# Group B attention: an item's value products in front of the next item's probability transposes

## The chip, the cores and the metric

The kernel runs on one core of a Trainium2 chip. The metric is the device time of one execution in microseconds (us). A core has a matmul engine (TensorE, PE in the profile; its weight loads are listed as PEld), a vector engine (VectorE, DVE), a scalar engine (ScalarE, ACT), GpSimd (POOL) and a queue that starts transfers (SyncE, SP). Each engine works through its own list of instructions in order; they meet only at semaphores, on which an engine waits until another has counted far enough.

## What is computed

Two layers of an encoder over 1024 tokens of width 1024, in float32. Each layer is: RMSNorm; one projection to the queries, keys and values of two groups of heads; group A (8 query heads, 2 key heads, sliding window, a learned sink per head); group B (8 heads, each chunk of 64 tokens attends to itself and the 8 chunks before it, with a learned bias by relative distance); an output projection; a gated MLP with a short convolution; and a gated per-layer input. The change lies in group B:

```python
def chunked_relpos_attention(q, k, v, q_gain, k_gain, rel_table):
    q = rmsnorm(q, q_gain)
    k = rmsnorm(k, k_gain)
    ...
    scores = jnp.einsum('bcqhd,bclhd->bchql', qc, kb).astype(jnp.float32) * (HEAD_DIM ** -0.5)
    ...
    scores = scores + bias[None, None]
    scores = jnp.where(valid, scores, NEG_INF)
    probs = jax.nn.softmax(scores, axis=-1)
    out = jnp.einsum('bchql,bclhd->bcqhd', probs.astype(v.dtype), vb)
```

## The kernel before

The attention stage of a layer runs group B and then group A. Its unit of work is an item: 128 query rows (row tile t, 0 to 7) of one head, so group B has 64 items a layer, numbered n = 8 * head + t. An item of group B sees up to five key tiles of 128 (one for t = 0, two for t = 1, and so on, five from t = 4). It goes through these steps, each on one engine:

- `score(n)` on PE (line 2210): query times keys into a PSUM bank pair; two products of up to 512 columns, or four of 320 where there are five key tiles. Two bank pairs are used in turn.
- `add_bias(n)` on DVE (line 1618): adds the bias, writes the scores to SBUF and keeps the row maximum.
- `exp(n)` on ACT (line 1115): the exponential, with the row sum. Two buffers in turn.
- `transpose_p(n)` on PE (line 2240): one transpose for each key tile, into bank 4, and bank 5 for the fifth. There is one such place only, so an item's transposes overwrite those of the item before.
- `copy_p(n)`: ACT (line 1135) copies the first four tiles from PSUM to SBUF, DVE (line 1638) the fifth. Two buffers in turn.
- `values(n)` on PE (line 2259): transposed probabilities, as weights, times values; two products a key tile in the profile, into a bank of the head.
- After the last item of a head, `finish` on DVE (line 1655 and after) divides by the row sums.

`depth("B")` sets how far the steps run ahead of one another: score three items ahead of values, exp two, transposes one. In the pass for item n PE does score(n + 3), transpose_p(n + 1), values(n) and then, in the passes of t = 0, 1 and 2, transposes of the next heads' queries and keys (`fill`, line 2184), which ACT (line 1097) and DVE (line 1593) take up. In the same pass ACT does the fills of the pass before, exp(n + 2) and copy_p(n + 1), DVE the fills of the pass before, add_bias(n + 3) and copy_p(n + 1).

Both transpose_p(n + 1) and values(n) call `copied(n)`, which waits for the ACT copy of item n and, from t = 4 on, for the DVE copy:

```python
pe.wait_ge(s_pt_act, L * PT_ACT + i * ic + (ibase + n + 1))
if n % TT >= 4:
    pe.wait_ge(s_pt_dve, L * PT_DVE + i * 8
               + (ibase // 2 + n // TT * 4 + n % TT - 3))
```

Group A uses the same function with pairs of items (`span` is 2) and other depths. PE's list calls the function for the first two heads of group B, in a loop for the next ones, for the last two, and then for group A. In the last head of group B the first scores of group A stand between the last transposes and the value products (the call with "lead").

Of the kernel before, what the change touches and what calls it, by code (L numbers as in the profile page):

```python
# [167 lines left out]
def window(kind, t):  # L168

    if kind == "B":  # L170
        return P * min(5, t + 1), 0
    return (WIN_A, HD) if t else (P, P)


def key_tiles(kind, t):

    if kind == "B":
        return [(j, max(0, t - 4) + j) for j in range(min(5, t + 1))]
    return [(0, t - 1), (1, t)] if t else [(1, 0)]
# [13 lines left out]
def fill_number(kind, head):  # L193

    return sum(len(fills(kind, x)) for x in range(head))


def fills_behind(kind, heads, n):


    t = n % TT
    if kind == "B":
        return [(n // TT + 1, f) for f in {0: (0, 1), 1: (2,), 2: (3,)}.get(t, ())]
    head = n // TT + 2
    return [(head, f) for f in {2: (0,), 4: (1,), 6: (2, 3)}.get(t, ()) if head < heads and f < len(fills(kind, head))]


def kv(kind, head):

    return head % 2 if kind == "B" else head // A_GROUP % 2  # L210


def depth(kind):


    return (2, 1, 3, 2, 1, 1) if kind == "B" else (4, 4, 4, 4, 2, 2)


def trunk(nc, x, p_cols, w_qkv, w_o, w_up, w_down, w_gate, w_proj, norm_cols, conv_cols,
# [6 lines left out]
    with ctx:  # L226
# [262 lines left out]
        def score_bank(kind, n):  # L489
            if kind == "A":  # L490
                return ps[:, n // 2 % 2, n % 2 * 256:n % 2 * 256 + 256]
            return psf[:, n % 2 * 1024:n % 2 * 1024 + 1024]
# [10 lines left out]
        def buffer(x, kind, n):  # L503

            if kind == "B":
                return x[:, n % 2, :]
            return x[:, :, :].rearrange("p b n -> p (b n)")[:, n % 4 * 256:n % 4 * 256 + 256]
# [110 lines left out]
        def settled(eng):  # L618


            eng.sem_inc(passed[eng], 1)
# [1391 lines left out]
        def _(pe):  # L2013
# [5 lines left out]
            with pe.Fori(0, DEPTH) as L:  # L2019
# [136 lines left out]
                def attend(kind, heads, i, ibase, ic, fbase, fc, first, last, part=None):  # L2156
                    n_items = heads * TT
                    n_s, n_t, lead_s, _, lead_t, span = depth(kind)

                    def within(first_item):  # L2160

                        return [n for n in range(first_item, first_item + span) if n < n_items or not last]
# [25 lines left out]
                    def item(n):  # L2188
                        return L * ITEMS + i * ic + (ibase + n + 1)

                    def score(n):
                        t, hd = n % TT, n // TT
                        if t == 0:

                            own = 2 if kind == "B" and first and hd == 0 else 4 if kind == "B" or hd == 0 else 2
                            pe.wait_ge(s_fill_low, L * FILLS + i * fc + (fbase + fill_number(kind, hd) + own))
                        if t == 4 and kind == "B" and first and hd == 0:
                            pe.wait_ge(s_fill_low, L * FILLS + i * fc + (fbase + 4))
                        if kind == "B" and (n >= n_s or not first):

                            pe.wait_ge(s_scores_biased, item(n - n_s))
                        if kind == "A" and n % 2 == 0 and n >= n_s:
                            pe.wait_ge(s_scores_biased, item(n + 1 - n_s))
                        keys, _ = window(kind, t)
                        k0 = (t + 1) * P - keys
                        w = keys if keys <= HALF else keys // 2
                        for c in range(0, keys, w):
                            at = c // w * HALF
                            for part in range(2):
                                done = nc.tensor.matmul(score_bank(kind, n)[:, at:at + w],  # L2210
                                                        qs[:, hd % 2, t * P:(t + 1) * P],
                                                        ks[:, kv(kind, hd), part, k0 + c:k0 + c + w],
                                                        start=part == 0, stop=part == 1)
                        done.then_inc(s_scores_ready, 1)

                    def copied(n):

                        if kind == "A":
                            if n // 2 % 2:
                                pe.wait_ge(s_pt_act, L * PT_ACT + (B_ITEMS + n // 4 + 1))  # L2220
                            else:
                                pe.wait_ge(s_pt_dve, L * PT_DVE + (B_HEADS * 4 + n // 4 + 1))
                            return
# [5 lines that stand above are left out]
                    def transpose_p(n):  # L2229
                        pe.wait_ge(s_p_ready, item(n))  # L2230
                        if kind == "B" and first and n == 0:
                            pe.wait_ge(s_fill_low, L * FILLS + 3)
                        if n >= n_t or not first:
                            copied(n - n_t)
                        if kind == "B" and n % TT == 4:

                            pe.wait_ge(s_fill_low, L * FILLS + i * fc + (fbase + fill_number(kind, n // TT + 1) + 3))
                        for j, _ in key_tiles(kind, n % TT):
                            c = j * P + pt_bank(kind, n) * HALF + (n % 2 * 256 if kind == "A" else 0)
                            done = nc.tensor.transpose(psf[:, c:c + P],  # L2240
                                                       buffer(probs, kind, n)[:, j * P:(j + 1) * P], ident[:, :])
                        done.then_inc(s_pt_full, 1)

                    def values(n):
                        t, hd = n % TT, n // TT
                        copied(n)
                        if kind == "B" and t == 0:

                            pe.wait_ge(s_vn_ready, L * B_HEADS + i * 2 + (ibase // TT + hd + 1))
                        elif t == 0:  # L2250

                            pe.wait_ge(s_head_done, L * 16 + (B_HEADS + hd + 1))
                        tiles = key_tiles(kind, t)
                        for j, kt in tiles:
                            if kind == "B":
                                v = v_nat[:, kv(kind, hd), kt, :]
                            else:
                                v = qkv[:, kt, A_V + hd // A_GROUP * HD:A_V + (hd // A_GROUP + 1) * HD]
                            done = nc.tensor.matmul(ps[:, 6 + hd % 2, t * HD:(t + 1) * HD],  # L2259
                                                    buffer(probsT, kind, n)[:, j * P:(j + 1) * P], v,  # L2260
                                                    start=j == tiles[0][0], stop=j == tiles[-1][0])
                        done.then_inc(s_pv_done, 1)
# [16 lines left out]
                    for n in range(0, n_items, span):  # L2279
                        t, hd = n % TT, n // TT  # L2280
                        for m in within(n + lead_s):
                            score(m)
                        for m in within(n + lead_t):
                            transpose_p(m)
                        if kind == "B" and last and n == n_items - 2:

                            pe.wait_ge(s_scores_biased, item(n_items - 1))
                            settled(pe)
                            attend("A", A_HEADS, 0, B_ITEMS, 0, B_FILLS, 0, True, True, "lead")
                        for m in range(n, n + span):  # L2290
                            values(m)

                        for x in fills_behind(kind, heads, n):
                            fill(*x)

                attend("B", 2, 0, 0, 0, 0, 0, True, False)
                with pe.Fori(0, B_HEADS // 2 - 2) as i:
                    attend("B", 2, i, 2 * TT, 2 * TT, 8, 8, False, False)
                attend("B", 2, 0, B_ITEMS - 2 * TT, 0, B_FILLS - 8, 0, False, True)
                attend("A", A_HEADS, 0, B_ITEMS, 0, B_FILLS, 0, True, True)  # L2300

# [230 lines left out]
```

## Time and profile before

| | |
|---|---|
| median of 3 runs | 2551.97 us (2551.85 to 2552.51) |
| profiled execution | 2552.51 us, its span 2550.7 us |
| mean granted TensorE clock | 0.999 of full speed |
| PE busy | 2511.9 us (98% of the span) |
| DVE, ACT, POOL busy | 1377.1, 1307.5, 1015.8 us |
| DMA, mean over the span | 88 GB/s |

Busy times come from one profiled execution. A row of the timeline gives the start, the duration, the engine, the line, the operation with its output and inputs, and how many instructions of a kind were merged into it; in brackets stands the idle time before it and the engine and line whose signal ended it. The duration of a row of PE runs to the modelled end of its last matmul, which overlaps the start of the next row. A row of PEld gives the weight loads, which run ahead of their matmuls.

### The profile page before, as it was taken

To read this page: it belongs to the slowest core of one execution; us is meant where nothing else is said; L and a number is where in the kernel's file an instruction comes from. 1 tells how busy PE (TensorE), PEld (TensorE's weight loads), DVE (VectorE), ACT (ScalarE), POOL (GpSimd) and SP (SyncE) were. 2 spreads that over 40 slices of the span, in tenths; PEclk is the share of its full clock that TensorE was granted. 3 is DMA by queue.
4 is the path that set the end of the run, shared out by engine and by line. 5 is a ranking of instruction groups with operands and counts; after the bars stand their busy time and mean duration, and the time that the engine had idled before them with its cause. 6 is when DMAs were issued, how large, how long until landed. Compare 5 with 4: busy or idle time off the path is not lost.

```text
span 2550.7 us, 41875 instructions
## 1 busy us (share of the span) xinstructions
PE 2511.9 (98%) x13328; PEld 2189.9 (86%) x13328; DVE 1377.1 (54%) x2073; ACT 1307.5 (51%) x2190; POOL 1015.8 (40%) x749
## 2 busy tenths in 40 slices
PE   8999999999999999999999999999999999999999
PEld 7999998877888888888899999988788888888887
DVE  3114666176566568873241146752766566687733
ACT  4335776175555554344353367753755555543342
POOL 3354221238787760001124452201388788500011
PEclk9999999999999999999999999999999999999999
DMA  4111000323333348431111110003232332584312
GB/s 157 49 49 38 22 12 10 99 67 104 98 107 107 95 152 298 137 110 42 38 45 43 50 36 28 2 18 106 67 108 83 118 107 88 175 285 128 100 50 83
DMA packets 179770, 223.85 MB, mean 88 GB/s; under 512 B 7952, under 2 KB 110736, under 8 KB 179632
## 3 DMA queue, kind: packets, MB, share of 16 engines
q1 hardware_dynamic: 179040, 219.66, 27.0%
q0 software_dynamic: 592, 2.46, 0.3%
q8 instruction: 74, 1.21, 0.2%
q14 instruction: 64, 0.52, 0.1%
HBM read 169.08 MB, written 55.36 MB: 88 GB/s over the span
## 4 chain that ended last, share of the span: by engine, by line
PE 89%; issue 4%; ACT 3%; DVE 3%; POOL 1%; DMA 0%; ACTq 0%; DVEq 0%; SPq 0%; POOLq 0%
PE ps L2049 10%; PE ps L2050 10%; PE ps L2051 10%; PE ps L2414 10%; PE ps L2417 10%; PE ps L2416 10%; PE ps L2438 5%; PE ps L2439 5%; PE ps L2440 5%; PE ps L2259 5%; PE ps L2240 2%; PE ps L2210 2%; ACT probs L1115 1%; PE ps L2184 1%; PE ps L2088 1%
## 5 line engine op out<-in xcount | busy, mean ns | idle before, releaser
L824 POOL TENSOR_TENSOR w_hl<-w_raw,w_hl 128x1024 fp32r<-128x1024 f32 x84 | 201.0, 2393 | 1009.1 <-ACT w_hl L999 1009.1
L2049 PE MATMUL ps<-w_hl,xT 128*128 128x384 f32 (+1 forms) x1280 | 459.2, 359 | 1.2 <-DVE xT L1525 1.1
L2051 PE MATMUL ps<-w_hl,xT 128*128 128x384 f32 (+1 forms) x1280 | 456.1, 356 | 0.0
L2050 PE MATMUL ps<-w_hl,xT 128*128 128x384 f32 (+1 forms) x1280 | 456.0, 356 | 0.0
L999 ACT ACTIVATE w_hl<-w_raw 128x1024 fp32r<-128x1024 f32 x84 | 89.1, 1061 | 424.7 <-PE ps L2051 398.5
L2049 PEld LDWEIGHTS ps<-w_hl,xT 128*128 128x128 f32 x1280 | 240.3, 188 | 22.4 <-DVE xT L1525 2.8
L2051 PEld LDWEIGHTS ps<-w_hl,xT 128*128 128x128 f32 x1280 | 240.3, 188 | 20.3
L2050 PEld LDWEIGHTS ps<-w_hl,xT 128*128 128x128 f32 x1280 | 240.4, 188 | 18.9
L1542 DVE TENSOR_REDUCE q_sum<-sq 128x384 f32 x80 | 44.2, 553 | 272.4 <-ACT sq L1055 272.4
L1857 DVE SCALAR_TENSOR_TENSOR ps<-c_up,ccols,ps 128x1023 f32<-128x1023 f32 x84 | 107.8, 1284 | 151.5 <-ACT ps L1309 151.5
L1115 ACT ACTIVATE probs<-scores,neg_max 128x192 f32<-128x192 f32 (+5 forms) x256 | 144.3, 565 | 36.2 <-DVE neg_max L1618 35.6
L2438 PE MATMUL ps<-bd_two,ad 128*128 128x512 f32 x392 | 152.6, 389 | 0.0
L2440 PE MATMUL ps<-bd_two,ad 128*128 128x512 f32 x392 | 152.5, 389 | 0.0
L2439 PE MATMUL ps<-bd_two,ad 128*128 128x512 f32 x392 | 152.5, 389 | 0.0
L1836 DVE TENSOR_TENSOR c_up<-ps,kept 128x512 f32<-128x512 f32 x126 | 86.6, 689 | 115.4 <-ACT kept L1268 60.0
L1344 ACT ACTIVATE ad<-ad_raw 128x1024 fp32r<-128x1024 f32 x84 | 82.8, 986 | 108.6 <-DMA ad_raw<-v_rows 105.8
L2414 PE MATMUL ps<-x_four,ring_three 128*128 128x512 f32 x336 | 131.4, 391 | 3.7 <-POOL ring_three L936 3.7
L2414 PE MATMUL ps<-x_four,ring_four 128*128 128x512 f32 x336 | 131.2, 390 | 1.7 <-ACT kept L1268 1.5
L2210 PE MATMUL ps<-ks,qs 128*128 128x320 f32 (+5 forms) x640 | 130.9, 319 | 1.5 <-DVE neg_max L1618 1.5
L2417 PE MATMUL ps<-x_four,ring_three 128*128 128x512 f32 x336 | 130.8, 389 | 0.0
L2417 PE MATMUL ps<-x_four,ring_four 128*128 128x512 f32 x336 | 130.8, 389 | 0.0
L2416 PE MATMUL ps<-x_four,ring_three 128*128 128x512 f32 x336 | 130.7, 389 | 0.0
(271 smaller groups left out, 6249.3 us busy)
## 6 DMA issues: line engine op xcount, KB each, us to landing
ad_raw<-v_rows SPq DMA_DIRECT2D x70, 512.0 KB, 3.7
raw_a<-in_w_up SPq DMA_DIRECT2D x44, 512.0 KB, 4.9
raw_g<-in_w_up SPq DMA_DIRECT2D x44, 512.0 KB, 5.3
v_rows<-c_up SPq DMA_DIRECT2D x22, 1024.0 KB, 4.4
w_raw<-in_w_qkv SPq DMA_DIRECT2D x48, 384.0 KB, 3.2
wd_main<-in_w_down SPq DMA_DIRECT2D x30, 512.0 KB, 8.1
v_rows<-hc_g SPq DMA_DIRECT2D x22, 512.0 KB, 5.0
w_raw<-in_w_o SPq DMA_DIRECT2D x16, 512.0 KB, 3.3
```

Of the source, the lines that this page charges most:

```text
L824: nc.gpsimd.tensor_tensor(w_hl[:, slot % 2, 1, :], w_raw[:, slot % 2, :], w_hl[:, slot % 2, 0, :].bitcast(F), ALU.subtract) \
L1115: nc.scalar.activation(buffer(probs, kind, n)[:, c0:c0 + keys], buffer(scores, kind, n)[:, c0:c0 + keys], ACT.Exp, bias=neg_max[:, hp, t:t ...
L2049: nc.tensor.matmul(dst, lhs[:, k, 0, cols], wh, start=first, stop=False)
L2050: nc.tensor.matmul(dst, lhs[:, k, 0, cols], wl, start=False, stop=False)
L2051: return nc.tensor.matmul(dst, lhs[:, k, 1, cols], wh, start=False, stop=last)
L2210: done = nc.tensor.matmul(score_bank(kind, n)[:, at:at + w], qs[:, hd % 2, t * P:(t + 1) * P], ks[:, kv(kind, hd), part, k0 + c:k0 + c + w ...
L2414: nc.tensor.matmul(dst, wh, xs[:, 0, k], stop=False, skip_group_check=True, start=k == 0 and (q in (1, 2, 5) or (v, q) == (UNITS - 1, 4)))
L2416: nc.tensor.matmul(dst, wh, xs[:, 1, k], start=False, stop=False, skip_group_check=True)
L2417: mm = nc.tensor.matmul(dst, wl, xs[:, 0, k], start=False, stop=k == 3, skip_group_check=True)
L2438: nc.tensor.matmul(d_bank(n, t), xh[:, e, cols], wh[:, e], start=k == 0 and e == 0, stop=False)
L2439: nc.tensor.matmul(d_bank(n, t), xh[:, e, cols], wl[:, e], start=False, stop=False)
L2440: mm = nc.tensor.matmul(d_bank(n, t), xl[:, e, cols], wh[:, e], start=False, stop=k == STEPS_OF - 1)
```

## The change

On PE's list, group B's `values(n)` is called in front of `transpose_p(n + 1)` instead of behind it. For group A the order stays as it was, under a condition. No other engine's list is changed.

```diff
                         for m in within(n + lead_s):
                             score(m)
+                        if kind == "B":
+                            values(n)
                         for m in within(n + lead_t):
                             transpose_p(m)
                         if kind == "B" and last and n == n_items - 2:
...
                             attend("A", A_HEADS, 0, B_ITEMS, 0, B_FILLS, 0, True, True, "lead")
-                        for m in range(n, n + span):
-                            values(m)
+                        if kind == "A":
+                            for m in range(n, n + span):
+                                values(m)
 
                         for x in fills_behind(kind, heads, n):
                             fill(*x)
```

## Rows read from the trace of the kernel before

**Rows 1.** The page: busy times, and the chain that ended last, by engine.
```profile
PE 2511.9 (98%) x13328; PEld 2189.9 (86%) x13328; DVE 1377.1 (54%) x2073; ACT 1307.5 (51%) x2190; POOL 1015.8 (40%) x749
...
PE 89%; issue 4%; ACT 3%; DVE 3%; POOL 1%; DMA 0%; ACTq 0%; DVEq 0%; SPq 0%; POOLq 0%
```

**Rows 2.** Busy time by stretch: group B, first and second layer; start of group A.
```profile
core 0: us, PE busy (x) PEld busy (x) DVE busy (x) ACT busy (x) POOL busy (x), PEclk, DMA share, GB/s
228.00:354.00 126.00, 124.95 (x1042) 120.00 (x1043) 79.02 (x214) 98.40 (x231) 36.31 (x25) 1.00 0.07 19
1494.00:1620.00 126.00, 124.74 (x1039) 119.83 (x1039) 79.32 (x216) 98.20 (x230) 36.63 (x25) 1.00 0.07 19
354.00:400.00 46.00, 44.04 (x378) 40.70 (x376) 37.24 (x122) 35.15 (x113) 13.77 (x7) 1.00 0.04 13
```

**Rows 3.** Line 2240, waits (us, times): whole span, then 226 to 356 us.
```profile
  DVE probsT L1638: 6.1, 16
  ACT probs L1115: 5.8, 23
...
  DVE probsT L1638: 3.0, 8
```

**Rows 4.** Timeline of one head: T(5) to T(0) of the next.
```profile
315.25 0.29 DVE L1638 COPY probsT<-ps 128x128 f32<-128x128 f32 x1
315.59 0.53 PEld L2240 LDWEIGHTS ps<-ident,probs 128*128 128x128 f32 x5 [0.38 <-DVE probsT L1638]
315.59 0.77 PE L2240 MATMUL ps<-ident,probs 128*128 128x128 f32 x5
...
316.39 0.60 ACT L1135 ACTIVATE probsT<-ps 128x512 f32<-128x512 f32 x1
...
317.20 0.30 PEld L2210 LDWEIGHTS ps<-ks,qs 128*128 128x128 f32 x2
...
317.45 0.53 PEld L2240 LDWEIGHTS ps<-ident,probs 128*128 128x128 f32 x5
...
319.31 0.57 PEld L2240 LDWEIGHTS ps<-ident,probs 128*128 128x128 f32 x5
...
321.25 0.14 PEld L2240 LDWEIGHTS ps<-ident,probs 128*128 128x128 f32 x1
```

**Rows 5.** Timeline of the same head before that: T(3) to the bias add.
```profile
311.20 0.60 PE L2240 MATMUL ps<-ident,probs 128*128 128x128 f32 x4
...
311.63 0.78 PE L2259 MATMUL ps<-v_nat,probsT 128*128 128x64 f32 x6
...
312.25 0.61 PE L2184 MATMUL ps<-ident,q_nat 128*128 128x128 f32 x4
312.30 0.58 ACT L1135 ACTIVATE probsT<-ps 128x512 f32<-128x512 f32 x1
...
314.50 0.83 DVE L1618 CUSTOM_DVE_ANT_0 scores<-ps,bias 128x640 f32<-128x640 f32 x1
```

**Rows 6.** Timeline of the last head of the first layer.
```profile
347.04 0.53 PEld L2240 LDWEIGHTS ps<-ident,probs 128*128 128x128 f32 x5 [0.37 <-DVE probsT L1638]
...
347.54 1.20 PEld L2259 LDWEIGHTS ps<-v_nat,probsT 128*128 128x128 f32 x10
...
348.60 0.59 PEld L2240 LDWEIGHTS ps<-ident,probs 128*128 128x128 f32 x5
...
349.46 0.60 ACT L1135 ACTIVATE probsT<-ps 128x512 f32<-128x512 f32 x1 [0.21 <-PE ps L2240]
```

**Rows 7.** Timeline, copies and the weight loads that waited for them, two places.
```profile
228.34 0.26 ACT L1135 ACTIVATE probsT<-ps 128x128 f32<-128x128 f32 x1
...
228.65 0.20 PEld L2240 LDWEIGHTS ps<-ident,probs 128*128 128x128 f32 x2 [0.50 <-ACT probsT L1135]
...
363.91 0.56 DVE L1638 COPY probsT<-ps 128x384 f32<-128x384 f32 x1
...
364.60 0.74 PEld L2259 LDWEIGHTS ps<-qkv,probsT 128*128 128x128 f32 x6 [0.57 <-issue]
```

## The prediction

> **What bounds the kernel now.** I read the busy times and the chain that ended last first [rows 1]: the matmul engine (PE) is busy 98% of the span and carries 89% of the chain, so time added between two of its instructions is added to the end unless something later takes it back. The change touches one stage, so I took that stage by itself: group B runs from about 228 to 354 us in the first layer and from 1494 to 1620 in the second, 126 us each, with PE busy 124.95 and 124.74 us of it [rows 2]. PE sets the pace there too; ACT is busy 98.4 of the 126 (78%) and DVE 79.0 (63%). Then I asked what the probability transposes of line 2240 wait for [rows 3]: 6.1 us of waits on the vector engine's copy of line 1638, 16 times, that is 0.38 us once in each of the 16 heads (8 heads, 2 layers). The timeline shows where: at the transposes of the head's row tile 5 [rows 4]. Apart from about a microsecond where each stretch begins, nothing else stops PE in the stage, so any change of time has to come from new gaps or from that one.
>
> I write S, T, C and V for an item's score products, transposes, copy out of PSUM (ACT, and DVE for the fifth tile) and value products, and number items by row tile t = 0 to 7 of the head. One pass of PE's loop is now S(n+3), T(n+1), V(n), then head fills; after the change S(n+3), V(n), T(n+1), fills.
>
> **What the change does, part by part.** No instruction is added or removed, and no DMA moves. The group A branch keeps its order. What moves is V(n), with its waits, past T(n+1) on PE's queue alone.
>
> The gate. In the code V(n) and T(n+1) both begin with the wait copied(n): V reads the copy, T overwrites the one PSUM bank that the copy empties. T(n+1) also waits for its exponential, but ACT issues exponential n+1 before copy n, so that one is always there first. V(n) therefore becomes ready no earlier in its new place than T(n+1) was; nothing can be gained by letting it go first. What is lost is cover. Between T(n) and the first instruction that needs C(n), PE now does V(n-1), fills and S(n+3); afterwards only fills and S(n+3). Behind a waiting V(n) stand T(n+1), the fills and S(n+4); ACT waits for that T (copy n+1, exponential n+3) and DVE for that S.
>
> The price for tiles 5, 6 and 7. First the path through the copy, from weight load to weight load. T's first load to the start of the copy is 0.86 us where T follows V directly, as it will (348.60 to 349.46) [rows 6]. The copy of 512 columns lasts 0.60 [rows 4]. From the end of a copy to the load that waited for it there are two rows: 0.05 us (ACT, 228.34 + 0.26 = 228.60, load at 228.65) and 0.13 (DVE, 363.91 + 0.56 = 364.47, load of a V at 364.60) [rows 7]. The first is a T with the same kind of copy, the second a V with a further wait behind it; here V has a second wait too (DVE's copy, done by then), so I take the middle, 0.09, and keep both ends. From the first load of a ten-product V to that of the T behind it: 1.06 (347.54 to 348.60) [rows 6]. Sum: 0.86 + 0.60 + 0.09 + 1.06 = 2.61 us from one T to the next, 2.57 to 2.65. The same three blocks of work now take 315.59 to 317.45, to 319.31, to 321.25: 1.86, 1.86 and 1.94 us [rows 4]. So the three periods grow by 0.75, 0.75 and 0.67: 2.17 us a head (2.05 to 2.29). The S in between cannot hide it: the ones after T(5) to T(7) are those of the next head's tiles 0 to 2, and the first takes 0.25 us (317.20 to 317.45) [rows 4].
>
> Tile 4. Here T(5) already waits 0.38 us for DVE's copy; V(4) inherits that wait instead of ending it, since the chain behind it starts at C(3): copy at 312.30, behind it the split of a head fill on ACT and its other half on DVE, bias add at 314.50, copy at 315.25, T(5) at 315.59 [rows 4, 5]. T(3) starts at 311.20 and will start one V(2) later; V(2) takes 0.62 (311.63 to 312.25). 311.82 + 0.60 for T(3) + 0.03 (as from T(5)'s end, 315.59 + 0.77, to C(5) at 316.39) = 312.45, so C(3) starts 0.15 later than 312.30 and the chain with it. V(4) then starts 0.15 after the place where T(5) started, and T(5) one V behind it: +0.15. Were the chain unmoved it is 0; were every step of it delayed by the restart above, about 0.3.
>
> Tiles 0 to 3. T(0) has one tile, its copy is short, and S(3), the 512-column one, lies behind it: T(0)'s load to the end of its copy is about as long as T(0) plus S(3), so 0 to 0.1 us. Behind T(1) to T(3) stand four to eight fill transposes and an S of four products; at the 0.11 to 0.13 us of one product (1.06 / 10, 0.25 / 2) that is 0.9 us and more (my estimate), against at most 1.46 from T's load to the end of its copy, of which T itself fills 0.25 to 0.5: 0, and up to 0.2 if ACT, which has fills and exponentials to do there, is late.
>
> The last head of a layer has no S(n+3) for tiles 5 to 7. Its pass from T(5) to T(6) grows from 1.56 (347.04 to 348.60) to 2.61, by 1.05 [rows 6]; C(6) stands as open for another 1.05, while C(7) has group A's first scores over it. That is 2.1 against 2.17, so I count it as a head like the others.
>
> Sum: 2.17 + 0.15 = 2.32 us a head, 16 heads: 37 us. The profiled execution took 2552.51 us (span 2550.7 and 1.8 around it); 2552.5 + 37 = 2589.5. The median of the runs is 0.5 lower, so I say 2589. By the ends: 2.05 x 16 = 33 gives 2585; 2.29 + 0.3 + 0.2 = 2.8, x 16 = 45 gives 2597.
>
> **Rivals.**
>
> Cheaper gaps. If PE takes up work after a wait at once, and T's load comes no earlier before its copy than where T follows an S (315.59 to 316.39, 0.80) [rows 4], a period is 0.80 + 0.60 + 1.06 = 2.46. The three then grow by 0.60, 0.60 and 0.52; with tile 4's chain unmoved that is 1.7 x 16 = 27.5 us: 2580. For it: the 0.80 is as much a row as the 0.86. Against: both rows of a restart show some time, and T will follow a V.
>
> ACT becomes the bound from tile 0 to tile 3. ACT runs from the split of the k fills to copy 4 without idle time, and V(2) and V(3) now depend on copies inside that run. If each waits 0.3 us it is 0.6 x 16 = 10 more: 2599. Against: ACT is idle 22% of the stage, and slower passes give it more room.
>
> The other side: V(n) fills a hole. If T(n+1) were what PE waits for (its exponential late) while V(n) is ready, V in front would take the hole away, at most the 6.1 us of waits [rows 3]: 2546. It decides in favour of the change as soon as copied(n) comes before S(n+3) ends. For it: all 16 stops are at a T, and 5.8 us of waits on the exponential are listed for the same line [rows 3]. Against: those 16 name the copy, which V needs too, and the waits on the exponential lie in group A, whose order is kept: in the stretch from 226 to 356 us the list names DVE's copy, 3.0 us in 8 times, one copy on ACT and 0.3 us of issue, and no exponential [rows 3].
>
> Hidden, no change. It holds if S(n+3) and fills cover every copy; then 2552. S of 0.25 us against 1.46 us from T(5)'s load to the end of its copy speaks against it.
>
> The clock. The granted clock is 1.00 of full speed (2.4 GHz) in both group B stretches, and stays 1.00 from 354 to 400 us, where PE is idle 2 of 46 us in short stops [rows 2]. If it fell to 1.2 GHz for a tenth of the two stretches, the 250 us of PE work there would grow by up to 25 us: 2614. The Trainium skill ("TensorE: Matmul & The Clock Gate", section "A second HAM failure mode: psum-queue depth-cycling") says that a PE that idles briefly and often between groups of matmuls while it cycles through PSUM can be throttled again and again. By that rule the new stops, four a head, would invite it; the trace so far speaks against it, with stops of the same length at full clock.
>
> **How the numbers follow.** My forecast, gaps at tiles 4 to 7 of 2.0 to 2.8 us a head (2585 to 2597): 78%. Cheaper gaps (2575 to 2585): 9%. ACT bound (2597 to 2605): 4%. No change: 3%. The other side: 3%. The clock: 3%. The likeliest time is 2589. The range 2576 to 2600 takes in the forecast, nearly all of the cheaper gaps and the start of the ACT case. A measurement of this kernel tells 0.2% (5 us) from no change. Faster by more than that: 0.03; within it: 0.04; slower: 0.93.
>
> **What would show it.** In the profile of the changed kernel: idle time before line 2259, which now has next to none in group B, of 0.5 to 0.8 us for tiles 5, 6 and 7, put down to ACT's line 1135, and 0.3 to 0.6 for tile 4, put down to DVE's line 1638; none before line 2240; T to T of about 2.6 us for tiles 5 to 7; each group B stretch about 18.5 us longer; every other stage as long as before; the clock at 1.00. The prediction is wrong if V waits less than 0.4 us at tiles 5 to 7, if V(0) to V(3) wait too, if a later stage gives time back, or if T starts to wait for the exponential.

## The result and the profile after

The changed kernel is slower: 2595.92 us median of 4 runs (2590.94 to 2600.59) against 2552.2 (2551.85 to 2552.51), a ratio of 1.017 with a 95% interval of [1.0158, 1.0183]. The four runs lie at two levels, and their granted clock says which: 2590.94 and 2591.50 with a mean clock of 0.999, 2600.34 and 2600.59 with 0.995. The means of the two pairs are 2591.2 and 2600.5. So there are two things to explain: 39 us that every run pays, and 9.2 us more that two of the four pay. The median is the middle between the pairs and the time of no run. The profiled execution is one of the upper level (2600.59 us, span 2598.7).

The page of the profile, as in [rows 1], and the two group B stretches, longer now, as in [rows 2]:

```profile
PE 2532.1 (97%) x13328; PEld 2194.8 (84%) x13328; DVE 1379.6 (53%) x2073; ACT 1308.3 (50%) x2190; POOL 1016.5 (39%) x749
...
PE 90%; ACT 3%; DVE 3%; issue 3%; POOL 1%; DMA 0%; ACTq 0%; DVEq 0%; SPq 0%; POOLq 0%
```

```profile
226.00:380.00 154.00, 139.06 (x1067) 126.26 (x1066) 83.62 (x223) 101.29 (x237) 40.20 (x27) 0.97 0.06 16
1536.00:1670.00 134.00, 121.68 (x937) 111.12 (x937) 72.17 (x191) 87.44 (x203) 31.54 (x21) 0.96 0.06 16
```

PE's work is the same in number. In group B it now stands still for a tenth of the time (139.06 of 154 us busy, where it was 124.95 of 126), and the granted clock of the two stretches is 0.97 and 0.96, where it was 1.00. ACT and DVE have no more to do than before.

Next the waits of PE's matmuls, whole span (engine, line, waited for: total us, times, longest):

```profile
PE ps L2259 <- ACT probsT L1135: 24.5, 46, 0.8
...
PE ps L2259 <- DVE probsT L1638: 6.3, 26, 0.3
```

Line 2259, the value products, had no wait on ACT's copy before. Now it has 46: three in each of 16 heads, less one in the last head of each layer, where group A's first scores stand in front of V(7). Of the 26 on DVE's copy, 10 were there before, in group A; the other 16 are one a head. The 0.38 us wait of the transposes in [rows 3] is gone.

Where they lie is seen in one head at full clock, from tile 3's fill to the next head's tile 0; this is the place of [rows 4, 5]:

```profile
325.03 0.60 PE L2184 MATMUL ps<-ident,q_nat 128*128 128x128 f32 x4
...
325.23 0.60 ACT L1135 ACTIVATE probsT<-ps 128x512 f32<-128x512 f32 x1
...
325.77 0.69 ACT L1097 ACTIVATE qs<-ps,qk_cols 128x512 fp32r<-128x512 f32 x1
325.92 1.00 PEld L2259 LDWEIGHTS ps<-v_nat,probsT 128*128 128x128 f32 x8
...
326.79 0.59 PEld L2240 LDWEIGHTS ps<-ident,probs 128*128 128x128 f32 x5
...
327.28 0.82 DVE L1618 CUSTOM_DVE_ANT_0 scores<-ps,bias 128x640 f32<-128x640 f32 x1
...
328.03 0.29 DVE L1638 COPY probsT<-ps 128x128 f32<-128x128 f32 x1
...
328.37 1.19 PEld L2259 LDWEIGHTS ps<-v_nat,probsT 128*128 128x128 f32 x10 [0.44 <-DVE probsT L1638]
...
329.43 0.59 PEld L2240 LDWEIGHTS ps<-ident,probs 128*128 128x128 f32 x5
...
330.29 0.29 DVE L1638 COPY probsT<-ps 128x128 f32<-128x128 f32 x1 [1.04 <-PE ps L2240]
330.29 0.60 ACT L1135 ACTIVATE probsT<-ps 128x512 f32<-128x512 f32 x1 [1.22 <-PE ps L2240]
...
331.01 1.19 PEld L2259 LDWEIGHTS ps<-v_nat,probsT 128*128 128x128 f32 x10 [0.72 <-DVE probsT L1638]
331.02 1.32 PE L2259 MATMUL ps<-v_nat,probsT 128*128 128x64 f32 x10 [0.59 <-ACT probsT L1135]
...
332.07 0.59 PEld L2240 LDWEIGHTS ps<-ident,probs 128*128 128x128 f32 x5
...
334.70 0.59 PEld L2240 LDWEIGHTS ps<-ident,probs 128*128 128x128 f32 x5
...
336.29 1.19 PEld L2259 LDWEIGHTS ps<-v_nat,probsT 128*128 128x128 f32 x10 [0.72 <-DVE probsT L1638]
...
337.35 0.20 PEld L2240 LDWEIGHTS ps<-ident,probs 128*128 128x128 f32 x1
...
337.77 0.28 ACT L1135 ACTIVATE probsT<-ps 128x128 f32<-128x128 f32 x1 [1.12 <-PE ps L2240]
...
338.17 0.30 PEld L2259 LDWEIGHTS ps<-v_nat,probsT 128*128 128x128 f32 x2 [0.41 <-issue]
338.34 0.26 PEld L2240 LDWEIGHTS ps<-ident,probs 128*128 128x128 f32 x2
```

Read T to T (the loads of line 2240): 329.43, 332.07, 334.70, 337.35 are 2.64, 2.63 and 2.65 us apart, where [rows 4] have 1.86, 1.86 and 1.94. In each, the copy on ACT (330.29) starts 0.86 us after T's load, lasts 0.60, and the V that needs it loads at 331.01, after 0.72 us without a weight load. The bracket names DVE, but DVE's copy of that tile took 0.29 us beside ACT's 0.60 and had long been done; PE's matmul row (331.02) names ACT and shows a shorter stop, 0.59 us, as the matmuls before it end later than their loads.

The clock is seen at the end of group B, here in the first layer (stretch, busy time and count of PE and PEld, then DVE, ACT, POOL, granted clock, DMA):

```profile
365.00:370.00 5.00, 3.48 (x29) 3.01 (x29) 1.02 (x4) 2.25 (x6) 0.00 (x0) 1.00 0.00 0
370.00:375.00 5.00, 5.00 (x26) 5.00 (x27) 1.01 (x6) 1.09 (x3) 0.00 (x0) 0.52 0.01 3
375.00:380.00 5.00, 5.00 (x26) 5.00 (x26) 2.49 (x13) 2.80 (x8) 1.44 (x1) 0.50 0.01 2
380.00:385.00 5.00, 4.97 (x42) 4.58 (x41) 3.91 (x14) 3.30 (x11) 2.35 (x2) 0.96 0.00 0
```

For some 10 us PE runs at 1.2 GHz. Its rows just there, in the last head, show what it did before:

```profile
367.21 1.32 PE L2259 MATMUL ps<-v_nat,probsT 128*128 128x64 f32 x10 [0.76 <-ACT probsT L1135]
368.37 0.72 PE L2240 MATMUL ps<-ident,probs 128*128 128x128 f32 x5
369.85 2.12 PE L2259 MATMUL ps<-v_nat,probsT 128*128 128x64 f32 x10 [0.76 <-ACT probsT L1135]
```

Two waits of 0.76 us, with nothing between T and V, and then ten value products in 2.12 us instead of 1.32. The second layer shows the same (0.53 and 0.50 from 1660 to 1670 us). Some 10 us at half speed cost about 5 us of work, twice: an estimate of 10 us from these rows, beside the 9.2 us between the two levels.

### The profile page after: what moved, and what is told of

It reads as the page before. It is cut to its first block, busy times and chain, and to the rows that moved or that the text cites. A ratio compares the mean times of both kernels' runs of the same rounds, so it can differ in the third digit from the quotient of the medians.

```text
span 2598.7 us, 41939 instructions
## 1 busy us (share of the span) xinstructions
PE 2532.1 (97%) x13328; PEld 2194.8 (84%) x13328; DVE 1379.6 (53%) x2073; ACT 1308.3 (50%) x2190; POOL 1016.5 (39%) x749
## 4 chain that ended last, share of the span: by engine, by line
PE 90%; ACT 3%; DVE 3%; issue 3%; POOL 1%; DMA 0%; ACTq 0%; DVEq 0%; SPq 0%; POOLq 0%
PE ps L2049 10%; PE ps L2051 10%; PE ps L2050 10%; PE ps L2417 10%; PE ps L2420 10%; PE ps L2419 10%; PE ps L2259 6%; PE ps L2441 5%; PE ps L2442 5%; PE ps L2443 5%; PE ps L2240 3%; PE ps L2210 2%; PE ps L2184 2%; ACT probsT L1135 1%; PE ps L2088 1%
## 5 line engine op out<-in xcount | busy, mean ns | idle before, releaser
L2259 PEld LDWEIGHTS ps<-v_nat,probsT 128*128 128x128 f32 x960 | 121.9, 196 | 48.5 <-DVE probsT L1638 41.4
L2259 PE MATMUL ps<-v_nat,probsT 128*128 128x64 f32 x960 | 132.2, 281 | 27.8 <-ACT probsT L1135 24.5
L1135 ACT ACTIVATE probsT<-ps 128x512 f32<-128x512 f32 (+3 forms) x160 | 85.3, 533 | 104.8 <-PE ps L2240 103.1
L2417 PE MATMUL ps<-x_four,ring_three 128*128 128x512 f32 x336 | 131.4, 391 | 3.7 <-POOL ring_three L936 3.7
L2417 PE MATMUL ps<-x_four,ring_four 128*128 128x512 f32 x336 | 131.2, 390 | 1.7 <-ACT kept L1268 1.5
```

Source lines behind the costliest of these rows:

```text
L2417: nc.tensor.matmul(dst, wh, xs[:, 0, k], stop=False, skip_group_check=True, start=k == 0 and (q in (1, 2, 5) or (v, q) == (UNITS - 1, 4)))
```

## The experiments

My theory: the change takes away the cover of the copy, 2.36 us in each head (18.10 from 319.67 to 337.77, where tile 0's copies of the kernel before lie 15.74 apart), and where the clock falls it is the last head that does it, as only there nothing covers V at tiles 5 and 6. The copies are these, two of the kernel before and then the earlier one of the changed kernel:

```profile
306.00 0.28 ACT L1135 ACTIVATE probsT<-ps 128x128 f32<-128x128 f32 x1 [0.50 <-PE ps L2240]
321.74 0.28 ACT L1135 ACTIVATE probsT<-ps 128x128 f32<-128x128 f32 x1 [0.50 <-PE ps L2240]
...
319.67 0.28 ACT L1135 ACTIVATE probsT<-ps 128x128 f32<-128x128 f32 x1 [1.12 <-PE ps L2240]
```

**Seven heads changed, or only the last.** The first kernel restricts the change, the second turns the condition round:

```diff
-                        if kind == "B":
+                        if kind == "B" and not (last and n >= n_items - TT):
                             values(n)
...
-                        if kind == "A":
+                        if kind == "A" or not (not (last and n >= n_items - TT)):
                             for m in range(n, n + span):
                                 values(m)
```

> The change in the first seven heads of each layer, the last head of group B as before. Theory (each changed head costs its lost cover, 2.37 us by the head period of 18.10 against 15.73; the clock falls at the end of group B only because the last head has no score products between its transposes and value products at tiles 5 to 7): 14 x 2.37 = 33, so 2585.4 us in every execution, granted clock 0.999, no second level 9 us higher. Rival (the clock falls because the stops of the whole stage add up): still some executions near 2594 with a clock of 0.995.

Measured: 2586.23 us (2585.64 to 2587.10, 4 runs), ratio 1.0135 [1.0119, 1.0150], the clock 0.999 in all four. Four runs are few for the clock: a fall that comes in every second execution would stay away from all four once in 16 times, so that the first seven heads never bring it about is likely here, not shown.

> The change in the last head of group B alone, both layers; the first seven heads as before. Theory: two heads at about 2.4 us, 2557 us, and where the clock falls at the end of the stage 9 us more in some executions (2566), since it is this head's stops that do it. Rival (the stops of the whole stage add up): 2557 in every execution, clock 0.999.

Measured: 2556.89 us median of 8 runs, ratio 1.0034 [1.0022, 1.0045]: five at 2556.75 to 2556.93 with a clock of 0.999 or 1.0, three at 2565.21 to 2565.89 with 0.995 or 0.996. Two heads cost 4.7 us at full clock, and these two alone are enough to make the clock fall in some executions. The 34 us of fourteen heads and the 4.7 of two add up to the 39 of sixteen. The profiled execution is one with the clock at 0.999, and its last head has the same two waits:

```profile
349.59 1.32 PE L2259 MATMUL ps<-v_nat,probsT 128*128 128x64 f32 x10 [0.76 <-ACT probsT L1135]
...
352.23 1.32 PE L2259 MATMUL ps<-v_nat,probsT 128*128 128x64 f32 x10 [0.76 <-ACT probsT L1135]
```

The second is at full speed here, 1.32 us, where it was 2.12 in the changed kernel. So the waits alone do not settle whether the clock falls; what else does is open.

**The same place, another item.** Value products in front of the transposes, but those of the item before:

```diff
-                        if kind == "B":
-                            values(n)
+                        if kind == "B" and (n or not first):
+                            values(n - 1)
                         for m in within(n + lead_t):
                             transpose_p(m)
...
+                    if kind == "B" and last:
+                        values(n_items - 1)
```

> Value products stand in front of the transposes of item n+1, as in the change, but are those of item n-1: between an item's transposes and the first instruction that needs its copy stand value products and score products again, as before the change. Theory (lost cover): no wait of 0.7 us before the value products, time within 3 us of before, 2550 to 2556. Rival (the place itself costs: weight loads of transposed probabilities ahead of transposes, or the head's last products coming at another time): about 2590, as the change.

Measured: 2549.96 us (2549.41 to 2550.55, 10 runs), ratio 0.9992 [0.9983, 1.0001]. The place in front of T costs nothing; waiting for one's own copy there does. It is 2 us under the kernel before, with an interval that just takes in no change, and its timeline shows that one wait was exchanged for another:

```profile
315.11 0.59 PEld L2240 LDWEIGHTS ps<-ident,probs 128*128 128x128 f32 x5
...
322.64 0.47 PEld L2184 LDWEIGHTS ps<-ident,k_nat 128*128 128x128 f32 x4
...
323.70 0.42 PEld L2184 LDWEIGHTS ps<-ident,k_nat 128*128 128x128 f32 x4 [0.60 <-DVE qkv L1658]
```

T(5) at 315.11 has no wait, where it had 0.38 us in [rows 4]: the head fills now come before V, so the chain over them to tile 4's copy starts earlier. In its place the second key fill waits for the end of the head on DVE, since the last V of the head comes later.

**Tiles 0 to 3 alone.**

```diff
-                        if kind == "B":
+                        if kind == "B" and n % TT < 4:
                             values(n)
...
-                        if kind == "A":
+                        if kind == "A" or not (n % TT < 4):
```

> The change at row tiles 0 to 3 alone; at tiles 4 to 7 value products behind the next transposes as before. Theory (copies of tiles 0 to 3 stay covered by fills and long score products; only the chain behind tile 4's wait starts up to 0.15 us later): 2552 to 2555. Rival (each moved item costs a like amount): half of the change's 38.5 us, 2571.

Measured: 2552.47 us (2552.02 to 2553.76, 10 runs), ratio 1.0002 [0.9993, 1.0011]. Half of the moved items cost 0.4 us in all, with no change inside the interval: no price for the move as such.

**No cover at all.** The whole change, and V in front of the score products too:

```diff
+                        if kind == "B":
+                            values(n)
                         for m in within(n + lead_s):
                             score(m)
-                        if kind == "B":
-                            values(n)
```

> The whole change, and the value products of item n also in front of the score products of item n+3, so that at tiles without head fills nothing at all stands between an item's transposes and the value products that need their copy. Theory (lost cover): waits grow by what the score products covered, 0.25, 0.32 and 0.43 us at tiles 5 to 7, about 0.5 each at tiles 0, 3 and 4 and up to 0.4 at tile 2, 2.6 to 3.0 us a head on top of the change: 2591 + 16 x 2.8 = 2636, 2625 to 2645 while the clock holds; with more stops of this kind the clock should fall more often, not in the last head alone, and the time could lie 10 to 100 us higher. Rival (order of products on the matmul engine costs, not cover): as the change, 2591 to 2601.

Measured: 2686.79 us (2676.91 to 2690.49, 4 runs), ratio 1.0513 [1.0496, 1.0530], the clock between 0.976 and 0.983. In a stretch of the profiled execution at full clock, the transposes of tile 4 of two heads in a row stand 21.21 us apart:

```profile
340.29 0.71 PE L2240 MATMUL ps<-ident,probs 128*128 128x128 f32 x5
...
361.50 0.71 PE L2240 MATMUL ps<-ident,probs 128*128 128x128 f32 x5
```

That is 3.1 us more than the change's 18.10, against 2.6 to 3.0 expected. Sixteen times that is 50 us, so 2641 at full clock by this estimate. The other 36 to 49 us I put down to the clock: it falls in the middle of the stage here, again and again.

```profile
325.00:330.00 5.00, 3.88 (x16) 3.38 (x16) 0.96 (x4) 1.60 (x5) 0.00 (x0) 0.50 0.00 0
330.00:335.00 5.00, 5.00 (x22) 4.66 (x22) 2.89 (x5) 2.83 (x7) 3.95 (x3) 0.50 0.00 0
335.00:340.00 5.00, 4.61 (x37) 4.12 (x36) 3.12 (x6) 3.94 (x8) 0.44 (x1) 1.00 0.00 0
```

My expectation left the clock's share at anything from 10 to 100 us; I could not size it from rows. Nor does the fall follow from the waits here: the head from 340.29 has four of 0.76 to 0.77 us, at tiles 4 to 7, and keeps full clock to the last one (350.85), while in the next head PE is slow from the third on (369.15):

```profile
350.85 1.32 PE L2259 MATMUL ps<-v_nat,probsT 128*128 128x64 f32 x10 [0.76 <-ACT probsT L1135]
...
369.15 2.39 PE L2259 MATMUL ps<-v_nat,probsT 128*128 128x64 f32 x10 [0.76 <-ACT probsT L1135]
```

**The wait of tile 4, and a faster kernel.** The kernel before with one move on DVE:

```diff
+                        if kind == "B" and t == 3:
+                            copy_p(n + 1)
                         if kind == "B":
                             for m in within(n + lead_s):
                                 add_bias(m)
-                        for m in within(n + lead_t):
-                            copy_p(m)
+                        if kind != "B" or t != 3:
+                            for m in within(n + lead_t):
+                                copy_p(m)
```

> The kernel before, with one move on DVE: in the pass where both are due, the copy of tile 4's fifth column block goes in front of the bias add instead of behind it. Theory (the 0.38 us wait once a head comes from that bias add, which stands behind the head fills): the wait goes, 16 x 0.38 = 6 us, 2546; part of it may turn up one item later, where the bias add now ends 0.3 us later: 2546 to 2550. Rival (ACT's copy is late as well, or the next wait takes its place): 2552.

Measured: 2549.23 us (2548.70 to 2550.74, 11 runs), ratio 0.9987 [0.9978, 0.9996]. A little over half of the 6 us. The bias add, now later, holds back the exponential, that holds back ACT's copy of tile 5, and T(6) follows at its end (line 2243 here is line 2240 of the kernel before):

```profile
314.35 0.83 ACT L1115 ACTIVATE probs<-scores,neg_max 128x640 f32<-128x640 f32 x1 [0.72 <-DVE neg_max L1618]
...
315.18 0.58 ACT L1135 ACTIVATE probsT<-ps 128x512 f32<-128x512 f32 x1
...
315.87 0.53 PEld L2243 LDWEIGHTS ps<-ident,probs 128*128 128x128 f32 x5
```

Then value products one item later, but the head's last ones at their old place:

```diff
-                        if kind == "B":
-                            values(n)
+                        if kind == "B" and n % TT:
+                            values(n - 1)
                         for m in within(n + lead_t):
                             transpose_p(m)
+                        if kind == "B" and t == TT - 1:
+                            values(n)
```

> As the kernel with value products one item later, but the last value products of a head are issued where they were before the change. There the wait at tile 4 was gone (the fills start earlier by one item's value products) and a new one of about 0.4 us stood before the second key fill, for the end of the head on DVE. Theory: with the head's end at its old place that wait goes too, and the 0.38 us a head is gained in full: 2552 - 6 = 2546. Rival (the two waits are one and the same slack of DVE): 2550, as there.

Measured: 2547.51 us (2547.25 to 2548.70, 11 runs), ratio 0.9982 [0.9973, 0.9991]. A head now takes 15.42 us, tile 0 to tile 0, against 15.74:

```profile
304.38 0.28 PE L2240 MATMUL ps<-ident,probs 128*128 128x128 f32 x1
...
319.80 0.28 PE L2240 MATMUL ps<-ident,probs 128*128 128x128 f32 x1
```

> The kernel before this one and DVE's move of the copy of tile 4 together. Theory: both take away the same wait, so no more than either alone: 2546, within 2 us. Rival (two different waits): the gains add, 2540 to 2543.

Measured, with both edits above in one kernel: 2547.53 us (2547.17 to 2548.86, 11 runs), ratio 0.9981 [0.9972, 0.9990]. The two take away the same wait and do not add. Both kernels beat the one before by 5 us; the simpler is the one without DVE's move.

## Why the prediction was right

It forecast 2589 us by 37 us of new waits. The runs at full clock took 2591, 39 us more than before, so the mechanism and its size held; the rest of the measured median is the clock, which I had as a rival of little chance. That the median lies under the 2600 us to which I had taken the range is luck: two of the four runs are above it, and with one more of them the median would be too. By its steps:

- **The gate.** Right. V waits for its own copy, T waits for nothing any more, and none of the 46 waits names the exponential. One item later removes the loss, which shows that V's dependence on C(n) is the cause and not its place.
- **Tiles 5 to 7.** Predicted 2.61 us a period and 2.17 a head more, measured 2.64, 2.63, 2.65, together 7.92 (329.43 to 337.35), and so 7.92 - 5.66 = 2.26 more. The term that was small is the restart: I took 0.09 between two rows, and it is 0.12 (330.29 + 0.60 to 331.01). The row of a V with a second wait behind it, 0.13 in [rows 7], was the nearer one.
- **Tile 4.** Predicted +0.15, measured 0: T(4) to T(5) is 2.64 us (326.79 to 329.43), and 2.45 before (313.14 to 315.59) plus the 0.19 by which V(4)'s loads are longer than V(3)'s (1.06 against 326.79 - 325.92). The step that failed is "the chain behind it starts at C(3)". C(3) does come later, 0.20 us after the fill starts (325.03 to 325.23) where [rows 5] have 0.05; but ACT's split starts 0.74 after the fill both times (325.77; 312.99 before), and the bias add 2.25 after it (327.28; 314.50). The chain starts at the fill. Tiles 0 to 3 changed alone, which delays C(3) in the same way (fill at 312.57, copy at 312.77), cost next to nothing. The rows of the kernel before that [rows 4, 5] do not have, the third for the next point:

```profile
312.99 0.69 ACT L1097 ACTIVATE qs<-ps,qk_cols 128x512 fp32r<-128x512 f32 x1
...
313.14 0.62 PEld L2240 LDWEIGHTS ps<-ident,probs 128*128 128x128 f32 x5
...
322.89 0.37 PEld L2240 LDWEIGHTS ps<-ident,probs 128*128 128x128 f32 x2
```

- **Tiles 0 to 3.** Predicted 0 to 0.1 for tile 0. Its V does wait (0.41 us at 338.17), and T(0) to T(1) takes 0.99 us; before it took 1.64 (321.25 to 322.89), of which V(7)'s 1.06 has moved away and V(0)'s 0.17 has come: 0.75. That is +0.24. Between tiles 1 and 4, 0.14 comes back (2.36 less 2.26 less 0.24). V(1) to V(3) do not wait. I had named a wait of V(0) to V(3) as a sign against the prediction; V(0) alone shows it.
- **The sum.** 2.36 x 16 = 37.8 against 37. That the two are so close is in part luck, as misses of opposite sign cancel: tile 4's 0.15 did not come, and tiles 5 to 7 took 0.09 and tiles 0 to 3 0.10 (0.24 less 0.14) more than the sum had for them. Of the 1.2 us left to 39, most lies in two heads of each layer: from tile 0 to tile 0 the third takes 18.47 us (264.94 to 283.41) and the fifth 18.16 (301.51 to 319.67), where the others take 18.1. With the 15.74 and 15.72 of the kernel before, that is 0.37 and 0.08 more than 2.36, 0.9 us in both layers. In the third, the query fill behind T(2) waits for DVE's half of the key fill, which the prediction did not have as a wait at all:

```profile
268.53 0.66 PE L2184 MATMUL ps<-ident,q_nat 128*128 128x128 f32 x4 [0.29 <-DVE ks L1593]
```

- **The clock.** I gave it 3% and a tenth of the stage. It came in two of four executions, and in the profiled one for 10 us at the end of each group B. The reason against it, "stops of the same length at full clock" in group A, compared stops that are not alike: on PE's matmul rows those are 0.33 us, as in this row of the kernel before, the new ones 0.4 to 0.6 in the first seven heads and 0.76 in the last.

```profile
364.60 0.88 PE L2259 MATMUL ps<-qkv,probsT 128*128 128x64 f32 x6 [0.33 <-DVE probsT L1638]
```

The Trainium skill ("TensorE: Matmul & The Clock Gate", section "A second HAM failure mode: psum-queue depth-cycling") says that short idle times between groups of matmuls can throttle PE repeatedly. The trace agrees in the last heads (0.76 us twice, then 0.52 of full speed) and throughout the kernel without cover (0.976 on the mean), and not in the first seven heads, where 0.4 to 0.6 us three times a head left the clock at 1.00. In the prediction I spread the price over the stage; I should have asked where the stops are longest, which is the last head, whose missing score products I had noted. They are no closer together there: from V to V it is 2.64 us in the last head (367.21 to 369.85) as in the others (328.38 to 331.02). Whether their length or the missing score products count, and why one execution falls and another does not, no run shows.

- **The rivals.** Cheaper gaps: no, the periods are at the upper end. ACT as the bound: no wait at tiles 1 to 3. The other side, and no change: excluded by the interval.

## What to carry to other kernels

In a loop over items on one in-order engine, a consumer belongs behind work that does not depend on its producer: count what stands between the producer and the first instruction that needs its result, and move an item's consumer only together with its lead. Where that cover runs out at the end of a loop, look at the waits there first: two long ones in a row went here with a fall of the matmul clock in some executions, and then the same kernel has two times.

## What I had not expected of the hardware

The matmul clock fell to half for some 10 us after two waits of 0.76 us with 1.9 us of work between them (367.21 to 369.85 less the wait), in some executions of a kernel and not in others (by the time and the mean clock, 2 of 4 with the change, 3 of 8 with the last head alone, none of 4 without the last head). The same two waits at the same distance are in an execution where it held. A second wait behind the one that ends last, already satisfied, goes with 0.12 us from the end of the copy to PE's next weight load, where a wait in last place goes with 0.05 (328.03 + 0.29 to 328.37 for tile 4, where DVE's wait is the last one). Both numbers are from rows whose waits stand in that order; no run changed the order alone, so that the second wait is the reason is not shown.
